# New homes for row-stage tiles, and earlier places in the queue for four down slabs

## What was changed

Tiles of the row stage change slots: shift2 and n2g trade 7 and 9, xtmp goes from 19 to 23, x1q from 22 to 16, gate2 from 20 to 8 (where scale2 lies until shw is made, so its load now waits for `shw_ready`). That leaves slots 19 to 22 free once mix_r is made. SyncE loads `dn(1, 0)` and `dn(1, 1)` there, then `dn(0, 0)` and `dn(0, 2)` into the halves of the w_out slots whose rows the first pass has read (the new semaphore `half_used`), then `dn(0, 1)` and `dn(0, 3)` into the other halves when these are read. The gate_up slabs of expert 1 follow in a changed order of homes, and `dn(1, 2)` comes last.

```diff
--- before.py
+++ after.py
@@ -242,9 +242,9 @@
 
         x1 = at_slot(4, "x1", [P, TT, D])
         gate1 = at_slot(6, "gate1", [P, D])
-        shift2 = at_slot(7, "shift2", [P, D])
+        shift2 = at_slot(9, "shift2", [P, D])
         scale2 = at_slot(8, "scale2", [P, D])
-        n2g = at_slot(9, "n2g", [P, D])
+        n2g = at_slot(7, "n2g", [P, D])
         h2 = at_slot(10, "h2", [P, TT, D])
         h2T = at_slot(12, "h2T", [P, KT, T])
         bgu = at_slot(14, "bgu", [NE, 2 * D])
@@ -272,7 +272,7 @@
         icmp = rt("icmp", [P, NE])
         least = rt("least", [P, MAXB])
         biasT = at_slot(16, "biasT", [P, NE, 4, 4])
-        xtmp = at_slot(19, "xtmp", [P, TT, NC])
+        xtmp = at_slot(23, "xtmp", [P, TT, NC])
         isum = rt("isum", [P, 1])
         ss2 = rt("ss2", [P, 3])
         shcol = rt("shcol", [P, KT])
@@ -280,8 +280,8 @@
         shw = rt("shw", [P, NE])
         rs2 = rt("rs2", [P, 2])
         assert rt.at <= base + 4 * SLOT
-        x1q = at_slot(22, "x1q", [P, D])
-        gate2 = at_slot(20, "gate2", [P, D])
+        x1q = at_slot(16, "x1q", [P, D])
+        gate2 = at_slot(8, "gate2", [P, D])
 
         yo = at_slot(4, "yo", [P, TT, D])
         yq = at_slot(6, "yq", [P, D])
@@ -347,7 +347,7 @@
 
             return raw[:, RING_ORDER[cc // 2], 4 * (cc % 2):4 * (cc % 2) + 4, :].rearrange("p k n -> p (k n)")
 
-        ODD = (17, 6, 8, 14, 12, 4, 0, 2)
+        ODD = (17, 6, 12, 8, 14, 4, 0, 2)
         odd = [at_slot(n, f"odd{u}", [P, 2 * D]) for u, n in enumerate(ODD)]
 
         def gu_slab(u, p):
@@ -405,22 +405,25 @@
                 sp.dma_start(raw[:, slot_of(n), :, 0:w], wview(src)[:, :, j * NC:j * NC + w])\
                   .then_inc(S(f"w_loaded{n % SRING}"), 16)
 
-            ring_free = {1: used(NS - 3), 3: (S("tx_mm"), 3), 4: (S("y_mm"), 3), 5: (S("y_mm"), 3), 2: used(NS - 2),
-                         0: used(NS - 1)}
-            for cc in range(EC):
+            ring_free = {1: used(NS - 3), 3: (S("tx_mm"), 3), 4: (S("y_mm"), 3), 5: (S("y_mm"), 3)}
+            for cc in range(KT):
                 sp.wait_ge(*ring_free[RING_ORDER[cc // 2]])
-                if cc < KT:
-                    load_gu(sp, 0, cc, 0)
-                else:
-                    load_dn(sp, 0, cc - KT, 0)
-            free = {17: (S("wo_mm"), 4), 6: (S("h2_ready"), TT), 8: (S("h2_ready"), TT), 14: (S("bias_T"), 1),
+                load_gu(sp, 0, cc, 0)
+            sp.wait_ge(S("mixr_ready"), 1)
+            for u in range(2):
+                load_dn(sp, 1, u, 1)
+            for n, u in enumerate((0, 2)):
+                sp.wait_ge(S("half_used"), n + 1)
+                load_dn(sp, 0, u, 0)
+            for j, u in enumerate((1, 3)):
+                sp.wait_ge(*used(NS - 2 + j))
+                load_dn(sp, 0, u, 0)
+            free = {17: (S("wo_mm"), 4), 6: (S("x1_ready"), 4), 8: (S("h2_ready"), TT), 14: (S("bias_T"), 1),
                     12: (S("router_mm"), 1), 4: (S("x1_out"), 16), 0: (S("init_mm"), 1), 2: (S("items_ready"), 5)}
             for u, n in enumerate(ODD):
                 sp.wait_ge(*free[n])
                 load_gu(sp, 1, u, 1)
-            for u, done in enumerate(((S("x1_ready"), 4), (S("ss_ready"), 2 * TT + 1), (S("items_ready"), 5))):
-                sp.wait_ge(*done)
-                load_dn(sp, 1, u, 1)
+            load_dn(sp, 1, 2, 1)
 
             def next_gu(e, before, p):
 
@@ -545,7 +548,7 @@
             pool.dma_start(brt[:, :], b_router[0].partition_broadcast(P)).then_inc(S("late2_in"), 16)
             pool.dma_start(shcol[:, :], mod_d[D:2 * D].rearrange("(p k) -> p k", p=P)).then_inc(S("late_in"), 16)
             pool.dma_start(shprod[:, :, :], w_router[0].rearrange("(p k) e -> p k e", p=P)).then_inc(S("late_in"), 16)
-            pool.wait_ge(S("mixf_ready"), 3)
+            pool.wait_ge(S("shw_ready"), 1)
             pool.dma_start(gate2[:, :], mod_d[3 * D:4 * D].partition_broadcast(P)).then_inc(S("late2_in"), 16)
             pool.dma_start(bgu[:, :], b_gate_up[0]).then_inc(S("late2_in"), 16)
             step(g.memset(stri[:, :], 1.0))
@@ -1821,10 +1824,10 @@
             pe.wait_ge(S("osq"), 2)
             head_sums(osq, 5)
             pe.wait_ge(S("mixf_ready"), 2)
-            mix_out(2, 0)
+            mix_out(2, 0).then_inc(S("half_used"), 1)
             pe.wait_ge(S("inv_ready"), 4)
             back_heads(oinv, 0, (1, 5), 17)
-            mix_out(3, 0)
+            mix_out(3, 0).then_inc(S("half_used"), 1)
             pe.wait_ge(S("mixf_ready"), 3)
             def turn_h2(t, n):
```

## The computation

```python
def reference(x, c, ...):
    mod = silu(c) @ w_ada + b_ada
    shift1, scale1, gate1, shift2, scale2, gate2 = split(mod, 6)
    p = modulate(rms_norm(x, norm1_g), shift1, scale1) @ w_in
    y = concat([rwkv7_mix(p[..., :RWKV_COLS], ...), fox_mix(p[..., RWKV_COLS:], ...)]) @ w_out
    x = x + gate1 * y
    h = modulate(rms_norm(x, norm2_g), shift2, scale2)
    x = x + gate2 * moe_ffn(h, ...)
    return rms_norm(x, final_g)

def moe_ffn(h, ...):                      # each token goes to 4 of 32 experts
    gates, experts = softmax(top_k(h @ w_router + b_router, 4))
    for each token and each of its experts e:
        gate, up = split(h @ w_gate_up[e] + b_gate_up[e], 2)       # 1024 x 2048
        act = min(gate, 7) * sigmoid(1.702 * min(gate, 7)) * (clip(up, -7, 7) + 1)
        out += gates * (act @ w_down[e] + b_down[e])               # 1024 x 1024
    return out
```

## Where the time went without the edit

| | us |
|---|---|
| median of 3 runs | 1288.14 (1286.3 to 1291.58) |
| profiled execution, its own time | 1289.65 |
| its span | 1287.9 |
| PE busy | 1080.9 (84%) |
| DVE busy | 308.6 (24%) |
| ACT busy | 197.3 (15%) |
| POOL busy | 104.7 (8%) |

### One profiled run, no edit

One profiled execution on the slowest core, in us unless ns is written; L12 is line 12 of the kernel. 1 busy time (PEld: TensorE's weight loads), 2 busy tenths in 40 slices (PEclk: granted clock), 3 DMA queues, 4 the chain that ended last, 5 costly groups with the idle time before them and its releaser, 6 DMA issues.

```text
span 1287.9 us, 28599 instructions
## 1 busy us (share of the span) xinstructions
PE 1080.9 (84%) x11075; PEld 514.8 (40%) x11076; DVE 308.6 (24%) x826; ACT 197.3 (15%) x443; POOL 104.7 (8%) x211
## 2 busy tenths in 40 slices
PE   4998999988996676666999999995778699969996
PEld 1776877635441111111444444441113244414443
DVE  0145344448220000000222112220001012212113
ACT  2230123322210000000111111110001011101112
POOL 8100002020000000000000001000000000000000
PEclk9899999988998777878999999998779899979999
DMA  9646335766999999999999989999999999999765
GB/s 351 221 138 245 109 130 175 269 241 258 422 421 422 421 422 422 422 422 422 422 422 421 422 351 424 422 422 421 422 423 421 422 423 421 422 422 421 303 273 233
DMA packets 81823, 459.35 MB, mean 357 GB/s; under 512 B 7086, under 2 KB 8208, under 8 KB 32480
## 3 DMA queue, kind: packets, MB, share of 16 engines
q1 hardware_dynamic: 74976, 418.96, 79.9%
q10 hardware_dynamic: 4976, 33.10, 6.2%
q0 software_dynamic: 1840, 6.85, 1.7%
HBM read 456.76 MB, written 2.12 MB: 356 GB/s over the span
## 4 chain that ended last, share of the span: by engine, by line
PE 45%; SPq 22%; DMA 18%; DVE 8%; issue 3%; ACT 2%; ACTq 1%; DVEq 0%
SPq L367 16%; PE bank L1915 16%; PE bank L1928 8%; PE bank L1490 7%; DMA raw<-in_w_gate_up 5%; DMA odd<-in_w_gate_up 5%; SPq L371 5%; DMA dn<-in_w_down 5%; DMA raw<-in_w_down 2%; PE bank L1888 2%; PE bank L1812 2%; PE bank L1937 2%; DMA raw<-in_w_ada 1%; PE bank L1455 1%; DVE aT L1376 1%
## 5 line engine op out<-in xcount | busy, mean ns | idle before, releaser
L1915 PE MATMUL bank<-raw,xT 128*32 128x512 f32 x1600 | 218.0, 675 | 84.5 <-DMA raw<-in_w_gate_up 72.7
L1915 PE MATMUL bank<-odd,xT 128*32 128x512 f32 x1664 | 214.2, 652 | 48.3 <-DMA odd<-in_w_gate_up 48.2
L1361 DVE TENSOR_TENSOR gated<-bank,bias_i 128x256 f32<-128x256 f32 x51 | 21.6, 424 | 623.3 <-PE bank L1937 623.3
L830 ACT ACTIVATE evg<-bank 128x512 f32<-128x512 f32 x51 | 30.5, 597 | 748.2 <-PE bank L1915 748.2
L1915 PEld LDWEIGHTS bank<-raw,xT 128*32 128x32 f32 x1600 | 49.6, 115 | 237.2 <-DMA raw<-in_w_gate_up 142.5
L1915 PEld LDWEIGHTS bank<-odd,xT 128*32 128x32 f32 x1664 | 54.1, 113 | 191.6 <-DMA odd<-in_w_gate_up 98.8
L572 POOL TENSOR_TENSOR gatehot<-onehot,gates 128x128 f32<-128x128 f32 x102 | 54.9, 558 | 891.1 <-PE bank L1904 877.2
L1928 PE MATMUL bank<-raw,aT 128*32 128x256 f32 x2016 | 120.0, 380 | 8.6 <-DVE aT L1376 6.3
L1490 PE MATMUL bank<-hT,raw 128*128 128x256 f32 (+1 forms) x496 | 115.5, 392 | 1.7 <-ACT hT L625 1.7
L1490 PEld LDWEIGHTS bank<-hT,raw 128*128 128x128 f32 (+1 forms) x496 | 94.2, 193 | 20.6 <-issue 5.6
L1928 PEld LDWEIGHTS bank<-raw,aT 128*32 128x32 f32 x2016 | 62.3, 110 | 59.5 <-DVE aT L1376 16.3
(11 more groups left out here) (402 smaller groups left out, 842.5 us busy)
## 6 DMA issues: line engine op xcount, KB each, us to landing
raw<-in_w_gate_up SPq DMA_DIRECT2D x128, 1024.0 KB, 28.6
odd<-in_w_gate_up SPq DMA_DIRECT2D x128, 1024.0 KB, 26.9
raw<-in_w_down SPq DMA_DIRECT2D x49, 1024.0 KB, 27.9
dn<-in_w_down SPq DMA_DIRECT2D x48, 1024.0 KB, 28.7
raw<-in_w_down ACTq DMA_DIRECT2D x31, 1024.0 KB, 9.1
raw<-in_w_ada SPq DMA_DIRECT2D x12, 2048.0 KB, 9.1
raw<-in_w_in SPq DMA_DIRECT2D x7, 2048.0 KB, 12.8
raw<-in_w_out SPq DMA_DIRECT2D x2, 2048.0 KB, 9.3
```

Of the source, the lines that this page charges most:

```text
L830: a.activation(evg[:, :], bank[0][:, :], ACT.Copy).then_inc(S("gu_ev"), 1)
L1915: g = mm(bank[0][j * CAP:(j + 1) * CAP, :], xT[:, u % 2, u // 2, :], gu_slab(u, p)[:, j * NC:(j + 1) * NC], start=u == 0, stop=u == KT - 1)
```

## Timing with the edit

The kernel needs nearly the same time, 0.47% less.

The changed kernel takes 1283.43 us (median of 14 runs, 1282.18 to 1285.58). Fourteen runs of the kernel before, in the same series, have a median of 1290.88 us. The ratio on record, with which this text works, is 0.9953, 95% interval 0.9944 to 0.9962, which is 6.1 us of 1290.88. The medians alone are 7.5 us apart (0.9942, just outside that interval), so the size of the gain is known to about a microsecond and a half. The predicted time, 1279.5 us, missed by 4 us, and 1283.43 lies inside the range of 1276 to 1285. The prediction was reckoned from the 1288.14 us of three runs, 2.7 us under the median of fourteen, and that is most of the 4 us. The saving is 6.1 us (7.5 by the medians) where 8.6 were forecast. Its interval, 0.38 to 0.56%, holds the 0.5% over which the prediction put a chance of 0.74, so whether the gain is larger than that is not decided.

What follows compares the result with a forecast made beforehand. The prediction took weight traffic to bound the kernel where the change acts: 3.8 slabs x 2.5 us, about 9 us gained, with perhaps a microsecond lost in the row stage. Reckoned from 1288.14 us, it forecast 1279.5 us, range 1276 to 1285.

Steps and rivals of the forecast that it cites:

- The price of a slab in the full queue: From 306 us on, at about 420 GB/s, a 1.05 MB slab costs 2.5 us; each byte removed brings the end forward.
- The step that failed: From 300 to 327 us, about 9.6 MB move as before, leaving three slabs instead of nearly seven: about 9 us gained.
- A reading ahead of this step: From 306 us on, the kernel before was said to move about 420 GB/s in every 6 us slice.
- the microsecond that it set aside for the row stage: Row stage: may lose a microsecond, as early slabs share engines with small loads up to 272 us and gate2 is asked later.
- 7 us of margin at 357 us: Behind 327 us: fifteen slabs last 37 us, to 364 us; the next eight homes come free from 357 us.
- The feared way to a slower kernel: Row stage: small loads held up, VectorE waits at 289 us, 15 us slip against 9 gained, near 1294 us; slower 0.05.

## Afterwards

### Why the prediction had the direction and the mechanism right, and the size too large

**The cause of the gain.** The kernel is 6.1 us faster (ratio 0.9953, interval 0.9944 to 0.9962) because the DMA queues are 2.6 MB further once the experts run. From 270 to 300 us, by the times of the kernel before, they moved 254 GB/s where they had moved 115, which is four slabs of 1.05 MB. In the next 45 us 1.6 MB of this were given back. Behind that, from 345 to 600 us, they move 422 GB/s in both kernels, and the end moves by what was gained: from the first gate_up matmul to the end of the program it is 954.4 us instead of 960.4. The tile homes alone, with every load at its old place, gave a ratio of 1.0006.

**The price of a slab in the full queue, 2.5 us, held.** With two gate_up slabs left out at 328 us, where the queue is full, the changed kernel became 4.5 us shorter from the first gate_up to the end, against 2 x 2.5 = 5.

**The step that failed: that as many bytes would move between 300 and 327 us as before.** The prediction counted eight slabs and the write of x1, 9.6 MB, on both sides, and so a gain of 3.8 slabs. The stretch of 28 us before the experts (300 to 328 us by the times of the kernel before; the thin stretch, below) moved 10.08 MB in the kernel before and 8.88 after, and the next 17 us lost another 0.38. So 4.17 MB were won and 1.58 given back: 2.59 MB, or 2.5 slabs, instead of 3.8. Eight slabs did find homes there by 321 us; what was left out is that loads which start one at a time leave the engines empty between them. The timeline of SyncE's queue in the kernel after, from narrow windows, has the starts one by one:

```profile
299.96 0.33 SPq L371 DMA_DIRECT2D raw<-in_w_down  x1
304.27 0.33 SPq L371 DMA_DIRECT2D raw<-in_w_down  x1
304.64 0.43 SPq L367 DMA_DIRECT2D odd<-in_w_gate_up  x1
310.27 0.33 SPq L367 DMA_DIRECT2D odd<-in_w_gate_up  x1
313.38 2.38 SPq L367 DMA_DIRECT2D odd<-in_w_gate_up  x3
320.67 0.33 SPq L367 DMA_DIRECT2D odd<-in_w_gate_up  x1
325.85 0.80 SPq L367 DMA_DIRECT2D odd<-in_w_gate_up  x2
```

And the DMA view of the same kernel from 298 to 338 us, one slice per microsecond:

```profile
GB/s 0 0 66 115 434 426 8 90 336 426 459 393 393 98 246 360 238 303 430 442 426 430 426 418 442 418 426 418 434 352 279 352 344 385 418 410 426 418 434 426
```

The load of 299.96 us is seen at full rate from 302 to 304 us, then there is a slice of 8 GB/s. The next two loads give way to a slice of 98 at 311 us, ahead of the one that started at 310.27. From 327 to 332 us the rate dips once more, to 279 at the lowest, because the loads of 325.85 us found only one slab still under way: that of 320.67 us, which landed at 329.0. The slab of 299.96 us landed 4.7 us after its start, by the profile's view of that one instruction:

```profile
L371 SPq DMA_DIRECT2D raw<-in_w_down x1: 327/327/327, 300.0 to 300.0; - x1
...
DMA to landing us min/median/max: 4.7/4.7/4.7
```

In the full queue a slab costs 2.5 us, so a slab by itself takes nearly twice its share. The Trainium skill, in "DMA: Bandwidth & Descriptors", section "Anatomy of one DMA — SWDGE (gpsimd) path", fits about 2.0 us plus bytes at 436 GB/s to loads issued by GpSimd; the estimate by it for 1 MiB is 4.4 us, and this trace, with a load of SyncE, agrees to 0.3 us.

A reading ahead of this step was off too. The prediction had the kernel before move about 420 GB/s in every slice from 306 us on; its slices from 306 and 312 us read 392 and 356, and only from 318 us on are they full. And the microsecond that it set aside for the row stage was not lost: the first gate_up started 1.6 us earlier in the profile, and 1.1 us earlier with the new homes alone, which won nothing.

**Why the same waits cost less before.** SyncE waited for homes about as long in the kernel before, where the thin stretch moved 360 GB/s and not 422 either. Its waits from 262 to 345 us, before (line, releaser: us in total, times, longest):

```profile
SPq L371 <- PE bank L1812: 47.5, 2, 44.0
SPq L367 <- DVE h L928: 7.8, 1, 7.8
SPq L367 <- DMA x_rows<-x: 5.6, 1, 5.6
SPq L367 <- PE bank L1973: 3.4, 1, 3.4
```

And after:

```profile
SPq L371 <- PE bank L1815: 33.1, 4, 14.5
SPq L371 <- DVE mix_r L1191: 12.0, 1, 12.0
SPq L367 <- DVE x L1223: 5.2, 1, 5.2
SPq L367 <- DMA x_rows<-x: 4.9, 1, 4.9
SPq L367 <- PE bank L1976: 4.8, 1, 4.8
```

Line L367 waits 7.8 + 5.6 + 3.4 = 16.8 us before and 5.2 + 4.9 + 4.8 = 14.9 us after in these rows. In the kernel before four down slabs were started between 301.4 and 306.5 us and covered part of those waits; the change had already loaded two of them, and with less in front of them the waits left the engines empty. With all four started there again, and only two slabs of expert 1 early, the rate of the stretch was back at 359 GB/s, against 317 in the changed kernel.

**Which slabs lost.** With the two slabs of expert 1 alone early, the thin stretch kept its 359 GB/s and 4.0 us were won (956.4 us against 960.4; ratio 0.9954, interval 0.9940 to 0.9968). With the two slabs of expert 0 alone early, those that go into the halves of the w_out slots, the stretch fell to 316 GB/s and 1.9 us were won (958.5 us; ratio 0.9985, interval 0.9977 to 0.9994). So the pair of expert 1 carries most of the gain, and the early loads into the half slots mostly carried bytes from one unfilled stretch into another. What they add to the other pair lies between nothing, by the ratios, and 2.0 us, by the traces (956.4 against 954.4) and by the medians (5.5 against 7.5 us won). Leaving out the two slabs that start at 300 and 304 us won only 0.4 us more than the change in the trace (954.0 against 954.4) and 0.6 us by the medians; the rate of the stretch fell from 317 to 240 GB/s, which is the bytes left out, so there it is short of homes and not of time. The timed ratio of that kernel, 0.9932, would allow 2.7 us.

**The queue did not run dry later.** The prediction gave it 7 us of margin at 357 us; from 345 to 600 us both kernels move 422 GB/s, as a mean.

**The row stage lost nothing.** The feared way to a slower kernel was that the two early slabs hold up the small loads, so that VectorE waits for them at 289 us. The timeline of the kernel after shows VectorE going from mix_f straight to the tile ahead of which it waits for those loads:

```profile
286.12 1.29 DVE L1204 TENSOR_TENSOR mix_f<-mix_f,bank 128x512 f32<-128x512 f32 x2 [2.29 <-PE bank L1511]
287.32 1.22 DVE L931 SCALAR_TENSOR_TENSOR scale<-scale,n2g 128x1024 f32<-128x1024 f32 x1
```

The small loads did get slower, that of shprod (the router's weights) from 9.9 to 15.4 us from issue to landing, but at 270.62 + 15.4 = 286.0 us it was there 1.3 us ahead of the 287.32 us at which VectorE went on. So the margin was small, and that it held was in part luck: the prediction gave this danger a small chance but no time for the landing.

### What to carry to other kernels

In this kernel a load moved to an earlier place paid its transfer time only where the stretch that it left stayed fed. So ask for each moved slab what stood behind it, and whether that has a free home by then. Where loads wait for homes one at a time, count the empty time after each as well as the transfer: two slabs left out at the front of such a stretch bought 0.4 us here by the trace (2.7 at most, by the ratio), and two left out behind it 4.5 of their 5 us. Lay two traces over each other at the first event behind the change, and add up bytes by stretch: for the change that account gave 6.1 us where the traces show 6.0, and over five other kernels it was off by up to 1.3 us.

### What the runs showed of the hardware that was not expected

A slab alone needed 4.7 us from start to landing where the full queue passes one each 2.5 us. The 1 MB write of x1, issued by GpSimd among SyncE's slabs, took 10.1 us to land in the changed kernel and 11.4 in the kernel before, and the gate_up slab that goes to the home of x1 had to wait for it. The Trainium skill says in "DMA: Bandwidth & Descriptors", section "Issuing engines are not separate DMA queues", that transfers interleave on the same 16 DMA engines whichever engine issues them. The 10.1 us beside the 4.7 of a slab alone fit that; no run has such a write by itself.

The start of the first gate_up moved between 325.5 and 329.0 us over the profiles of the seven kernels run here, with no tie to the time from there to the end (325.5 us goes with 958.5, 326.4 with 960.6 and with 954.0), so single spans should be compared from a common event.
